# Extra TensorE products: five before the first block, three behind each of four late expert rows

### What is the reference?

```python
def peer_ffn(xn, w_q, subkeys, u_tab, v_tab):
    ...
        gate = jax.nn.softmax(top, axis=-1)
        act = jnp.einsum('thkd,td->thk', u_tab[e], xb).astype(jnp.float32)
        hid = (gate * jax.nn.gelu(act, approximate=False)).astype(xb.dtype)
        return jnp.einsum('thk,thkd->td', hid, v_tab[e])
...
    for i in range(DEPTH):
        hn = rms_norm(h, norm_mix[i])
        proj = hn @ w_in[i]
        ...
        h = h + jnp.concatenate([o_gla, o_att], axis=-1) @ w_out[i]
        h = h + peer_ffn(rms_norm(h, norm_ffn[i]), peer_wq[i], peer_subkeys[i], peer_u[i], peer_v[i])
        gate = jax.nn.sigmoid(rms_norm(h, norm_ple[i]) @ w_ple_gate[i])
        h = h + (p[i] @ w_ple[i]) * gate
    return rms_norm(h, final_norm)
```

### Which lines change?

Behind its four warming products TensorE runs four more (256, 128, 128 and 128 columns), each of which waits for one of four memsets that GpSimd makes in a row, and a fifth of 256 columns that waits for the first transfer. The memset of the ones is parted, so that the first product waits for 256 of its 512 columns. Behind each of rows 58 to 61 TensorE runs three products of 256 columns on the ones, into half of a bank that nobody reads at that time.

```diff
-WARM = 4
+WARM, PACED = 4, (UC, P, P, P)
+KEPT = 4
...
+    paced = at("paced", [P, 3 * P], c + 6 * KB)
...
+    s_tick = sem("warm_tick")
...
+            for tick in range(len(PACED)):
+                if tick:
+                    pool.wait_ge(s_tick, tick)
+                nc.gpsimd.memset(paced[:], 0.0).then_inc(s_tick, 1)
+
             pool.wait_ge(s_gain, 1)
...
             for _ in range(WARM):
                 mm(bank[-1][:, 0:UC], ones[:, 0:P], ones[:, 0:UC], start=True, stop=True)
+            for tick, n in enumerate(PACED):
+                pe.wait_ge(s_tick, tick + 1)
+                mm(bank[-1][:, 0:n], ones[:, 0:P], ones[:, 0:n], start=True, stop=True)
+            pe.wait_ge(s_first[0], 16)
+            mm(bank[-1][:, 0:UC], ones[:, 0:P], ones[:, 0:UC], start=True, stop=True)
...
+            pe.wait_ge(s_dconst, 3)
             pe.wait_ge(s_rd, NT)
...
+                    if PAIRS - PARTED - KEPT <= j < PAIRS - PARTED:
+                        for _ in range(3):
+                            mm(ps.at("final")[:, UC:SEQ], ones[:, 0:P], ones[:, 0:UC], start=True, stop=True)
+
...
-            act.wait_ge(s_dconst, 2)
+            act.wait_ge(s_dconst, 3)
...
-            V_.memset(ones[:], 1.0).then_inc(s_dconst, 1)
+            V_.memset(ones[:, 0:UC], 1.0).then_inc(s_dconst, 1)
             V_.memset(eps[:], EPS).then_inc(s_dconst, 1)
+            V_.memset(ones[:, UC:], 1.0).then_inc(s_dconst, 1)
```

### What did one profiled run look like?

How to read it: one execution, slowest core, us unless ns; L and a number is a source line. 1 busy time by engine, 2 the same in 40 slices (tenths; PEclk the granted TensorE clock), 3 DMA queues, 4 the chain that set the end, 5 groups by cost and what they waited for, 6 DMA issues and landing times.

```text
span 358.0 us, 4673 instructions; the slowest of 8 cores (350.4 to 358.0 us)
## 1 busy us (share of the span) xinstructions
PE 296.8 (83%) x1679; PEld 194.0 (54%) x1679; DVE 205.1 (57%) x634; ACT 88.0 (25%) x194; POOL 98.3 (27%) x114
## 2 busy tenths in 40 slices
PE   5999999999999999874669976779958775666694
PEld 4888888989779798321225721227513222122273
DVE  3662456895122295668865488854588655555415
ACT  2666227527111242000300104000104000000063
POOL 4640000720000032524332233252322443314004
PEclk9899999999999999999999998899996899999899
DMA  7999799984999979999999999999999999999400
GB/s 181 309 311 326 236 282 309 333 288 147 288 330 339 337 232 272 326 330 330 341 333 334 342 333 334 328 339 322 338 333 333 327 331 335 340 326 325 147 2 29
DMA packets 17254, 104.52 MB, mean 292 GB/s; under 512 B 2256, under 2 KB 3408, under 8 KB 5968
## 3 DMA queue, kind: packets, MB, share of 16 engines
q0 software_dynamic: 9504, 67.11, 56.3%
q1 hardware_dynamic: 7728, 37.12, 32.4%
HBM read 103.96 MB, written 0.26 MB: 291 GB/s over the span
## 4 chain that ended last, share of the span: by engine, by line
PE 56%; DMA 22%; DVE 14%; ACT 4%; issue 2%; POOL 1%; DVEq 0%; POOLq 0%; ACTq 0%
DMA expert_row<-uv,expert 17%; PE bank L778 12%; PE bank L542 10%; PE bank L515 7%; PE bank L727 6%; DVE expert_row L1313 5%; PE bank L616 4%; DMA expert_row<-uv,last_expert_parts 3%; PE bank L503 2%; PE bank L504 2%; PE bank L505 2%; DVE diag L1318 2%; DVE hit L1291 2%; DMA gains_x_t_first_weights<-first 2%; PE bank L628 1%
## 5 line engine op out<-in xcount | busy, mean ns | idle before, releaser
L778 PE MATMUL bank<-expert_row,diag 128*128 128x512 f32 x256 | 131.6, 647 | 52.0 <-DVE diag L1318 49.2
L778 PEld LDWEIGHTS bank<-expert_row,diag 128*128 128x128 f32 x256 | 47.1, 201 | 127.8 <-issue 125.1
L475 POOL DMA_INDIRECT expert_row<-uv,expert x62 | 67.0, 1080 | 131.1 <-PE bank L778 110.5
L1313 DVE SCALAR_TENSOR_TENSOR expert_row<-expert_row,xf 128x1024 f32<-128x1024 f32 x64 | 78.4, 1224 | 41.9 <-DMA expert_row<-uv,expert 40.9
L983 ACT ACTIVATE gelu<-acts 128x1 f32<-128x1 f32 x64 | 13.0, 203 | 166.3 <-DVE expert_row L1313 166.3
L1318 DVE TENSOR_SCALAR diag<-dup,gelu,gate 128x128 f32<-128x128 f32 x64 | 26.3, 410 | 27.2 <-ACT gelu L983 26.5
L727 PEld LDWEIGHTS bank<-h_gained_t,w_raw 128*128 128x128 f32 x192 | 22.9, 192 | 3.8 <-issue 3.8
L727 PE MATMUL bank<-h_gained_t,w_raw 128*128 128x64 f32 x192 | 22.6, 272 | 0.0
L503 PE MATMUL bank<-w_high,xg_t_high 128*128 128x256 f32 x64 | 18.4, 288 | 0.0
L504 PE MATMUL bank<-w_low,xg_t_high 128*128 128x256 f32 x64 | 18.1, 283 | 0.0
L505 PE MATMUL bank<-w_high,xg_t_low 128*128 128x256 f32 x64 | 18.1, 283 | 0.0
(11 more groups left out here) (225 smaller groups left out, 388.9 us busy)
## 6 DMA issues: line engine op xcount, KB each, us to landing
w_raw<-weights SPq DMA_DIRECT2D x25, 1024.0 KB, 16.0
x_t_first_weights<-first SPq DMA_DIRECT2D x7, 640.0 KB, 13.3
x_rows<-x SPq DMA_DIRECT2D x4, 512.0 KB, 21.4
w_ple<-w_ple SPq DMA_DIRECT2D x2, 512.0 KB, 13.2
keys_t<-keys_t SPq DMA_DIRECT2D x1, 1024.0 KB, 20.5
expert_row<-uv,expert POOLq DMA_INDIRECT x62, 13.7
gains_x_t_first_weights<-first SPq DMA_DIRECT2D x1, 656.0 KB, 5.8
bias<-bias_near SPq DMA_DIRECT2D x1, 384.0 KB, 15.2
```

What stands on the lines that cost most here:

```text
L475: nc.gpsimd.indirect_dma_start(row[j % RING][:], None, ins["uv"], bass.IndirectOffsetOnAxis(ap=expert[:, j:j + 1], axis=0)).then_inc(s_row ...
L778: last = mm(acc[half][:], diag[j % DIAGS][:], row[j % RING][:, D + half * SEQ:D + (half + 1) * SEQ], start=False, stop=(j == PAIRS - 1))
L1313: V_.scalar_tensor_tensor(out=u, in0=u, scalar=1.0, in1=XF[:], op0=ALU.mult, op1=ALU.mult, accum_out=acts[:, j:j + 1]).then_inc(s_dot, 1)
```

### How fast was the old version?

| what | before |
|---|---|
| median of 3 runs | 358.51 us (357.19 to 359.43) |
| the profiled execution | 359.73 us |
| its span, slowest core (7) | 358.0 us |
| spans of cores 0 to 7 | 354.8, 350.4, 354.0, 356.5, 354.3, 351.0, 355.4, 358.0 us |
| TensorE busy | 296.8 us, 83% |
| VectorE, GpSimd, ScalarE busy | 205.1, 98.3, 88.0 us |
| moved by transfers | 104.52 MB, mean 292 GB/s |
| granted TensorE clock, 9 to 11 us, core 7 | 0.50 |
| granted TensorE clock, 337 to 340 us, core 7 | 0.50 |

### What was predicted before the run?

TensorE was taken to bound the kernel for a moment at both places, its clock low there. From 358.5 us, 1.5 for the start and about 0.9 for the tail came off, giving 356.1 us, range 353.8 to 358.7.

### Did it help?

Change in run time: -0.24%.

The changed kernel takes 357.70 us, the kernel before 358.68 us, medians of 42 runs each. The ratio is 0.9976, with a 95% interval of 0.9965 to 0.9988: about 0.9 us faster, where 2.4 us were forecast.

What follows compares the result with a forecast made beforehand.

Steps and rivals of the forecast that it cites:

- The clock at the start: First block: its 18 products last 5.81 us where the full clock should take 4.11, so 1.70 us are lost.
- The price of the warming: Ahead of the first block: added products, begun near 5.05, end between 6.9 and 8.4 us; if late, give back up to 0.8.
- What of it reaches the end: From first block to kernel end: nearly all of the start's gain was expected at the end, 1.5 us in the sum.
- The tail: Rows 62 and 63: low clock loses 1.5 us on the slowest core; about 0.9 us counted, as other cores then set the end.
- almost no delay: Products behind rows 58 to 61: about 1.3 us each row against row 61's 0.95 us slack, each row 0.3 us late.
- The rival: Start and tail: warming late, clock still falls, rows 62 and 63 pushed back 1 us, giving 359.5 us; no separate chance given.

### Why was the prediction right in direction and wrong in size?

**The main cause.** The kernel's time is that of its slowest core, and the change made the slowest core about 1.0 us shorter (354.3 to 353.3 us, ± 0.6) while the mean core stayed where it was (352.0 to 351.9 us, ± 0.3) and the fastest became 1.2 us longer. So what was gained is spread between the cores, and not 1.5 us on each. With the changed start alone the slowest core gained 0.9 us (± 0.6), with the products behind the rows alone it lost 0.3 us (± 0.6): the start makes the gain, and the tail makes none that shows. The start alone also narrows the spread from both sides, as the fastest core ends 0.6 us later with it.

**The clock at the start: right.** The forecast put the loss of the first block to the low clock at 1.70 us, from core 7. Over the eight cores of the kernel before it was between nothing and 2.8 us, 1.4 on the mean (18 products in 5.64 us against 4.28). With the added products the block runs at the full clock on all 24 cores of three traces, where it did on 6 of 24 without them.

**The price of the warming: left out of the sum.** The forecast counted on the added products to end between 6.9 and 8.4 us, gave up to 0.8 us back if they were late, and put nothing for it into the sum. (Its early end should be 6.7: 5.05 and half of 3.3.) By the records they ended between 7.1 and 7.8. On a core whose first weights come late, that is in time. On four of the eight cores of each of three traces the weights were split at 5.9 to 6.5 us, and the block waited for TensorE, 0.3 to 1.1 us; it is cores with early weights that ended first before, so the fastest core loses. On the mean of all cores the block begins 0.3 to 0.4 us behind the split weights, where it was 0.05 us. So by these records the start brings about 1.0 us to the mean first gather and not 1.5: 1.36 us from the clock less 0.33. Between two traces of one chip it is 1.0 us earlier; between the first traces before and after it is 1.4, but there the first weights also came 0.2 us earlier.

**What of it reaches the end: the step that failed.** The forecast expected nearly all of the start's gain at the end and put 1.5 us into the sum. With eight products put in behind the first block the mean first gather moved by about 6.6 us and the mean end by 7.2 us, so a shift that all cores share is passed on whole, within ± 0.4 us. Yet with the changed start alone the mean core gained only 0.4 us (± 0.3), where the first gathers came 1.0 us earlier; with the full change it gained 0.1 us (± 0.3), for first gathers about 1.1 us earlier. Between 0.6 and 1.0 us is lost from the first gather to the end. The products behind the rows can have a part in the larger figure (alone they cost the mean core 0.4 us, ± 0.4), but not in the smaller, and its cause is open. One candidate is that the gathers are slower when the cores run in step: the changed start narrows the spread of the first gathers from 4 or 5 us to between 0.8 and 1.4. Thirteen warming products, which brought all cores to their first gather within 1.1 us, made the mean core 1.7 us later for gathers about 1.1 us later. But from the mean first gather to the mean end it took 224.9 us, and in two traces of another chip with the cores 4 us apart 224.6 and 224.8 us. The mean core scatters by about 0.5 us from run to run, so single traces cannot tell.

**The tail: mis-sized, from 0.9 us to nothing.** The last two rows, 62 and 63, do run at the full clock now, 3.6 to 3.7 us on all eight cores, where the slowest core before took 5.40 us: 1.7 us are repaired on such a core, and not 1.5 (the forecast took 3.9 us for the pair at the full clock; it is 3.70). But such cores are few. Over the traces of four kernels without the added products, 7 of 32 cores had the low clock in the last rows; over three kernels with them, none of 24. That is about 0.3 us on the mean of the cores, an estimate from 1.4 to 1.7 us on each of the seven. The price was put at "almost no delay" from the slack of row 61, 0.95 us on one core. But the rows come unevenly: where row 61 is late, its three products (six records, not twelve; 1.3 us) end after both the diagonal and the data of row 62 are there. In the trace of the changed kernel they hold row 62 back by 0.6 to 0.9 us on five of eight cores, with the kept products alone by 1.4 us on two. The mean over the cores is 0.2 to 0.5 us in the three traces. A core ends 16.5 to 16.8 us after its row 63 in every trace, so each such delay reaches the end. From the start of the diagonal of row 62 to the end of row 63 the mean over the cores is 5.1 to 5.4 us without the added products and 5.1 to 5.3 us with them; the worst core is 7.2 us without and 5.6 us with. The repair and the cost cancel.

**The range and the rival.** The median of 357.7 us is inside the range (353.8 to 358.7), whose upper end was no gain at all. The rival said that the warming would be late with the clock still low, and that rows 62 and 63 would be pushed back by 1 us. The clock was not low; the warming was late on half of the cores, and the rows were pushed back on some, by 0.6 to 1.4 us.

### What carries over to other kernels?

Look at every core before a loss that one core shows is put into a sum: the slowest core of one execution has several losses at once, and mending them brings the time down only to where the next core stands. Work added to keep TensorE's clock up has to fit into the idle time of the core and the row that have least of it; ahead of weights that may come early, or behind a row that may come late, it delays what it was to speed up, here by 0.3 to 1.1 us at the start and by 0.6 to 1.4 us in the tail. A change can pay by narrowing the cores' spread while their mean stays the same, and only the spans of all cores over many runs show that.

### What did the runs show of the hardware?

The granted clock in the records, a share of full speed, can miss a stretch. In the trace of the kernel before, core 3 shows a granted clock of 1.00 from 9 to 13 us, and six products of the first block in each 2 us; core 1, also at 1.00, shows eleven such products from 9 to 11 us.

```profile
9.00:11.00 2.00, 2.00 (x6) 1.57 (x5) 1.20 (x2) 1.34 (x2) 2.00 (x4) 1.00 0.96 269
11.00:13.00 2.00, 2.00 (x6) 1.52 (x6) 1.62 (x2) 1.05 (x3) 1.20 (x2) 1.00 1.06 294
```

The durations, 2.93 us for six on core 3 and 1.52 us on core 1, are the safer evidence.

The kernel begins at less than half the pace of its tail: the four first warming products take 3.78 us on most cores (3.37 on the quickest), 0.94 us each, where a product of the same size takes 0.43 us in the tail (three in 1.30 us). The granted clock in the records is 1.00 there too (kernel before, core 3, 2 to 6 us). How long the low pace lasts differs by core: in the kernel with thirteen warming products, equal on every core and begun at 1.52 us, they take 7.62 us on core 4 and 8.63 us on core 5, and the first block follows at 8.78 us and at 9.80 us.

```profile
1.52 7.62 PE L530 MATMUL bank<-ones 128*128 128x256 f32 x26 [1.52 <-DVE eps L1035]
8.78 1.73 PE L542 MATMUL bank<-xg_t_high,first_high 128*128 128x512 f32 x6
...
1.52 8.63 PE L530 MATMUL bank<-ones 128*128 128x256 f32 x26 [1.52 <-DVE eps L1035]
9.80 1.74 PE L542 MATMUL bank<-xg_t_high,first_high 128*128 128x512 f32 x6
```

The idle time alone does not decide whether the clock is low. Before the first block core 5 of the kernel before was idle for 1.29 us and ran the block at the full clock (4.24 us for 18 products); core 1 of the kernel with eight products put in behind the first block was idle for 0.70 us and began it at the low one, 2.93 us for the first six.

```profile
6.00 2.93 PE L542 MATMUL bank<-xg_t_high,first_high 128*128 128x512 f32 x6 [0.70 <-DVE first_high L1040]
```

Before rows 62 and 63 core 2 of the kernel before was idle for 2.69 us and then ran at the full clock (3.70 us), core 7 was idle for 1.86 us and ran at the low one (5.40 us).

```profile
333.74 3.70 PE L778 MATMUL bank<-expert_row,diag 128*128 128x512 f32 x8 [2.69 <-DMA expert_row<-uv,last_expert_parts]
```
